# The second part of an encoder with features on the partitions and unsplit fp32 slabs as stationary operand

### What is the reference?

```python
for i in range(DEPTH):
    mod = (cond @ ada_w[i] + ada_b[i])[:, None, :]
    sh1, sc1, g1, sh2, sc2, g2 = jnp.split(mod, 6, axis=-1)
    h = modulate(rms_norm(x, norm_mix_g[i]), sh1, sc1)
    ...  # y: attention @ w_o (i = 0) or (b_gate * conv3(c_gate * u)) @ w_out (i = 1)
    x = x + g1 * y
    h = modulate(rms_norm(x, norm_ffn_g[i]), sh2, sc2)
    g, u = jnp.split(h @ ffn_w_in[i], 2, axis=-1)
    x = x + g2 * ((jax.nn.silu(g) * u) @ ffn_w_out[i])
return rms_norm(x, final_g)
```

### What does the change do?

In the whole second part features stand on the partitions. A slab is the stationary operand, unsplit, in two tiles of 64 columns, and the tokens move (66, or 64 in the last stages). The splits, the transposes and the broadcasts of the gates to rows are gone; the sums of squares are matmuls with a matrix of ones. The first part has 7 slab buffers instead of 6 and 2 buffers for high parts instead of 3; 13 more slab buffers join near its end. The tokens lie in class order in the first part. The first six of eight feature tiles of w_o are computed ahead of the last quarter's attention output, and the adaLN chunks that are used behind tile 40 stand half a slot earlier in the stream.

```diff
-RING, RING_MORE = 6, 5
-HI1, HI2 = 3, 2
+RING, MORE = 7, 13
+HI = 2
...
-SPLITS = [n for n in range(CONV_OUT) if n >= QKV_SLABS or STREAM[n][:2] in SPLIT_SLABS]
+SPLITS = [n for n in range(QKV_SLABS) if STREAM[n][:2] in SPLIT_SLABS]
...
+MORE_TIMES = (LAST_KEYS,) * 6 + (SLOTS - 1,) * 2 + (SLOTS - 0.3,) * 2 + (SLOTS,) * 3
...
-    return max(free, CHUNK_SLOT[c - HEAD_CHUNKS] - CHUNK_LEAD)
+    slot = CHUNK_SLOT[c - HEAD_CHUNKS]
+    return max(free, slot - CHUNK_LEAD) - (0.5 if slot >= QKV_TILES else 0)
...
-HIGHS_AT |= {QKV_TILES + 3: [WO], QKV_TILES + 4: [WO + 1, WO + 2]}
+AT["W"] = {QKV_TILES + 1: [WO, WO + 1], QKV_TILES + 2: [WO + 2], QKV_TILES + 3: [WO + 3]}
...
+        FREED = ((tile_done, LAST_KEYS),) * 6 + ((y_done, len(MIXES)),) * 2 + ((pv_done, QUARTERS),) * 2 + (
+            (mod_ready, JOBS * KT),) * 3
...
-                    w = slice(k * QF, k * QF + QF)
-                    if rows is NARROW:
-                        last = nc.tensor.matmul(ps[half(k % 2), f % FILL_BANKS, col:col + QF], parts[:, k, 0:m],
-                                                raw(n, w), start=(k < 2), stop=(k >= KT - 2))
-                    else:
-                        last = three(ps[rows, f % FILL_BANKS, col:col + QF], parts[:, k, 0:m], parts[:, k, m:2 * m],
-                                     hi(n, w), lo(n, w), k == 0, k == KT - 1)
+                for blk in (0, 1):
+                    for k in range(KT):
+                        if blk == 0 and ready is not None and k % per == 0:
+                            pe.wait_ge(ready[0], ready[1] + k // per + 1)
+                        for b in (0, 1):
+                            w = slice(k * QF + blk * P + b * DH, k * QF + blk * P + b * DH + DH)
+                            last = nc.tensor.matmul(ps[half(b), bank, blk * m:blk * m + m], raw(n, w), src[:, k, cols],
+                                                    start=(k == 0), stop=(k == KT - 1))
...
+                    for blk in range(KT):
+                        bank, c = DOWN_BANK + blk // 4, (blk % 4) * m
+                        for a in (0, 1):
+                            k = 2 * t + a
+                            for b in (0, 1):
+                                w = slice(a * D + blk * P + b * DH, a * D + blk * P + b * DH + DH)
+                                last = nc.tensor.matmul(ps[half(b), bank, c:c + m], raw(n, w), hid[:, k, cols],
+                                                        start=False, stop=(k == FT - 1 and blk % 4 == 3))
...
+                last.then_inc(x_upd, 1)
+
+            def norm(i):
+
+                cols = COLS[i]
+                m = cols.stop - cols.start
+                dve.wait_ge(x_upd, BEFORE[i] + GROUPS_OF[i])
+                g = aff if i < 3 else gain
+                halves = (slice(0, 4), slice(4, 8))
+                for k in halves:
+                    last = nc.vector.tensor_tensor(scaled[:, k, cols], x[:, k, cols], by_k(g, KT * (i + 1), k, m), ALU.mult)
+                link(last)
+                dve.wait_ge(std_ready, i + 1)
+                link(nc.vector.reciprocal(rstd[:, cols], std[:, cols]))
+                for k in halves:
+                    r = rstd[:, cols].unsqueeze(1).broadcast_to([P, 4, m])
...
+                    link(nc.vector.tensor_tensor(h[:, k, cols], scaled[:, k, cols], r, ALU.mult))
+                    nc.vector.tensor_tensor(h[:, k, cols], h[:, k, cols], by_k(modv, SHIFTS[i], k, m),
+                                            ALU.add).then_inc(h_ready, 1)
```

More of the change, by code:

```diff
@@ L117 @@
 SPLIT_SLABS = (("K", 1), ("K", 2))
-SPLITS = [n for n in range(CONV_OUT) if n >= QKV_SLABS or STREAM[n][:2] in SPLIT_SLABS]
+SPLITS = [n for n in range(QKV_SLABS) if STREAM[n][:2] in SPLIT_SLABS]
 SPLIT_NO = {n: i for i, n in enumerate(SPLITS)}
[L120 to L129, removed]
+COLUMN_BANKS = 4
 DOWN_BANK = 4
@@ L237, in release_time @@
     return last_tile(n)
+LAST_KEYS = QKV_TILES - 1
+MORE_TIMES = (LAST_KEYS,) * 6 + (SLOTS - 1,) * 2 + (SLOTS - 0.3,) * 2 + (SLOTS,) * 3
+assert len(MORE_TIMES) == MORE
 def raw_buffers():
     free = {k: k - RING for k in range(RING)}
-    free |= {k: QKV_TILES for k in range(RING, RING + RING_MORE - 1)}
-    free[RING + RING_MORE - 1] = SLOTS
-    free |= {k: release_time(CONV_OUT - 1) for k in range(RING + RING_MORE, RING + RING_MORE + HI1 + HI2)}
+    free |= {RING + i: time for i, time in enumerate(MORE_TIMES)}
     slots, before, uses, times, last = [], [], [], [], {}
@@ L550, in ada, with by_class, group, column_bank @@
             return raw1[:, HEAD_SLOTS[slot], a * D:a * D + D]
[L552 to L559, removed]
+        def by_class(t, m):
+            return t.rearrange("p (r m) -> p r m", m=m)
         def split(n):
             return n in SPLIT_NO
[L565 to L572, removed]
         def half(i):
             return slice(DH * i, DH * i + DH)
-        def cols_of(i):
-            return slice(HALF * i, HALF * i + HALF)
+        def group(i, g):
+            n = KT // GROUPS_OF[i]
+            return range(n * g, n * g + n)
+        def column_bank(n, first):
+            return (n - first) % COLUMN_BANKS
         ALL = slice(0, SLAB)
-        WIDE, NARROW = slice(0, T), slice(0, OWN)
+        FREED = ((tile_done, LAST_KEYS),) * 6 + ((y_done, len(MIXES)),) * 2 + ((pv_done, QUARTERS),) * 2 + (
+            (mod_ready, JOBS * KT),) * 3
         block = ctx.enter_context(nc.Block())
@@ L642, in highs @@
             def highs(upto):
-                for n in range(highs_done[0], min(upto + 1, CONV_OUT)):
+                for n in range(highs_done[0], upto + 1):
                     highs_done[0] = n + 1
@@ L744, in _ @@
                     take_turned(k)
-                if j == SLOTS - 1:
-                    for i in range(2):
-                        take_spread(0, i, SBANK + i)
                 for n in HIGHS_AT.get(j, ()):
@@ L833, in _, with square @@
[L833 to L846 removed]
+            def square(i):
+                for g in range(GROUPS_OF[i]):
+                    act.wait_ge(x_upd, BEFORE[i] + g + 1)
+                    ks = slice(group(i, g).start, group(i, g).stop)
+                    nc.scalar.activation(squares[:, ks, COLS[i]], x[:, ks, COLS[i]], ACT.Square).then_inc(sq_ready, 1)
+                act.wait_ge(ssq_ready, i + 1)
+                nc.scalar.activation(std[:, COLS[i]], ps[:, NORM_BANK, COLS[i]], ACT.Sqrt, bias=eps[:, 0:1],
+                                     scale=1.0 / D).then_inc(std_ready, 1)
@@ new lines, in gates @@
+            def gates(layer, first):
+                for i in range(PAIRS):
+                    n, c = first + 2 * i, layer * PAIRS + i
+                    act.wait_ge(tile_done, last_tile(n))
+                    if c >= 2:
+                        act.wait_ge(hid_ready, c - 1)
+                    cols = COLS[1 + 2 * layer]
+                    m = cols.stop - cols.start
+                    nc.scalar.activation(gate[:, c % 2, :, cols],
+                                         ps[:, column_bank(n, first), 0:2 * m].rearrange("p (a m) -> p a m", a=2),
+                                         ACT.Silu).then_inc(gate_ready, 1)
@@ L867, in _ @@
-            norm(3, NARROW, None, None)
+                act.wait_ge(tile_done, last_tile(n))
+                if i >= 2:
+                    act.wait_ge(cu_ready, i - 1)
+                nc.scalar.copy(ctok[:, i % 2, :, :], ps[:, column_bank(n, CONV_IN), 0:2 * T].rearrange(
+                    "p (a m) -> p a m", a=2)).then_inc(c_ready, 1)
+            square(2)
+            load_table(ACT.Silu)
+            gates(1, FFN_IN1)
+            load_table(ACT.Sqrt)
+            square(3)
         @block.vector
@@ L879, in lows @@
             def lows(upto):
-                for n in range(lows_done[0], min(upto + 1, CONV_OUT)):
+                for n in range(lows_done[0], upto + 1):
                     lows_done[0] = n + 1
@@ new lines, in by_k, with residual @@
+            def by_k(t, first, k, m):
+                return t[:, first + k.start:first + k.stop].unsqueeze(2).broadcast_to([P, k.stop - k.start, m])
+            def residual(i, g, bank):
+                cols = COLS[i]
+                m = cols.stop - cols.start
+                for c, k in enumerate(group(i, g)):
+                    last = nc.vector.scalar_tensor_tensor(out=x[:, k, cols], in0=ps[:, bank, c * m:c * m + m],
+                                                          scalar=modv[:, GATES[i] + k:GATES[i] + k + 1],
+                                                          in1=x[:, k, cols], op0=ALU.mult, op1=ALU.add)
+                last.then_inc(x_upd, 1)
@@ new lines, in gated @@
+            def gated(layer, first):
+                cols = COLS[1 + 2 * layer]
+                m = cols.stop - cols.start
+                for i in range(PAIRS):
+                    n, c = first + 2 * i + 1, layer * PAIRS + i
+                    dve.wait_ge(tile_done, last_tile(n))
+                    dve.wait_ge(gate_ready, c + 1)
```

(197 more changed lines are left out.)

484 lines of the change are left out of this document (118 added, 366 removed).

### What does the profiler show before the change?

One profiled execution on the slowest core, in us unless ns is written; L12 is line 12 of the kernel. 1 busy time (PEld: TensorE's weight loads), 2 busy tenths in 40 slices (PEclk: granted clock), 3 DMA queues, 4 the chain that ended last, 5 costly groups with the idle time before them and its releaser, 6 DMA issues.

```text
span 610.5 us, 11007 instructions; the slowest of 8 cores (596.6 to 610.5 us)
## 1 busy us (share of the span) xinstructions
PE 512.6 (84%) x4640; PEld 416.7 (68%) x4640; DVE 402.1 (66%) x642; ACT 221.0 (36%) x357; POOL 0.2 (0%) x4
## 2 busy tenths in 40 slices
PE   3228499799998999888986779999999899699962
PEld 1118388688887888767876769999856898466410
DVE  0896759496986688799442877878795895422203
ACT  4150121124113310413133746566684752233301
POOL 0000000000000000000000000000000000000000
PEclk9857698799889988989999888888889899799998
DMA  8999997986899889976699586999999599999992
GB/s 234 346 333 313 344 326 233 301 269 239 285 315 346 289 274 327 344 274 247 213 324 339 224 342 226 327 339 339 320 333 362 187 331 326 333 346 342 354 371 75
DMA packets 33483, 183.03 MB, mean 300 GB/s; under 512 B 4184, under 2 KB 4440, under 8 KB 17818
## 3 DMA queue, kind: packets, MB, share of 16 engines
q1 hardware_dynamic: 33434, 182.33, 87.4%
HBM read 182.05 MB, written 0.26 MB: 299 GB/s over the span
## 4 chain that ended last, share of the span: by engine, by line
PE 65%; DMA 14%; DVE 14%; issue 4%; ACT 2%; SPq 1%; DVEq 0%; ACTq 0%
PE ps L1252 12%; PE ps L1253 12%; PE ps L1254 11%; DMA ada_ring<-adaw 9%; PE ps L1349 8%; PE ps L1282 5%; DMA w_raw<-wstream 5%; PE ps L1224 4%; PE ps L1275 3%; PE ps L1293 2%; DVE w_lo L886 2%; DVE ada_ring L894 2%; PE ps L1240 2%; DVE w_raw L894 2%; PE ps L1184 2%
## 5 line engine op out<-in xcount | busy, mean ns | idle before, releaser
L894 DVE CUSTOM_DVE_ANT_0 ada_ring<-ada_ring,cond,ada_bias 128x1024 f32<-128x1024 f32 x88 | 109.9, 1282 | 45.0 <-DMA ada_ring<-adaw 44.3
L886 DVE TENSOR_TENSOR w_lo<-w_raw,w_hi 128x2048 fp32r<-128x2048 f32 x25 | 57.0, 2288 | 23.2 <-ACT w_hi L653 23.1
L1252 PE MATMUL ps<-w_hi,act_parts 128*66 128x256 f32 x184 | 55.1, 299 | 6.1 <-DVE w_lo L886 4.2
L1252 PE MATMUL ps<-h_hi,w_hi 128*128 128x512 f32 x128 | 54.2, 424 | 2.1 <-DVE rope_b L949 2.1
L1275 PE MATMUL ps<-h_near,w_raw 128*64 128x68 f32 x768 | 31.3, 249 | 29.5 <-DMA w_raw<-wstream 17.6
L1253 PE MATMUL ps<-w_hi,act_parts 128*66 128x256 f32 x184 | 54.7, 297 | 0.0
L653 ACT CAST w_hi<-w_raw 128x2048 fp32r<-128x2048 f32 x25 | 47.3, 1905 | 16.3 <-DMA w_raw<-wstream 14.9
L1253 PE MATMUL ps<-h_hi,w_lo 128*128 128x512 f32 x128 | 52.8, 412 | 0.0
L1254 PE MATMUL ps<-h_lo,w_hi 128*128 128x512 f32 x128 | 52.6, 411 | 0.0
L1254 PE MATMUL ps<-w_lo,act_parts 128*66 128x256 f32 x176 | 51.7, 294 | 0.0
L1275 PEld LDWEIGHTS ps<-h_near,w_raw 128*64 128x64 f32 x768 | 28.9, 159 | 33.2 <-issue 25.7
(11 more groups left out here) (144 smaller groups left out, 941.9 us busy)
## 6 DMA issues: line engine op xcount, KB each, us to landing
w_raw<-wstream SPq DMA_DIRECT2D x78, 1024.0 KB, 8.4
ada_ring<-adaw SPq DMA_DIRECT2D x88, 512.0 KB, 8.8
w_raw_more<-wstream SPq DMA_DIRECT2D x44, 1024.0 KB, 9.1
w_raw<-adaw SPq DMA_DIRECT2D x8, 512.0 KB, 17.9
x_all<-xT SPq DMA_DIRECT2D x4, 512.0 KB, 8.9
cond<-cb SPq DMA_DIRECT2D x1, 512.0 KB, 3.9
x_own<-xown SPq DMA_DIRECT2D x1, 264.0 KB
cos<-rope SPq DMA_DIRECT2D x1, 256.0 KB
```

Of the source, the lines that this page charges most:

```text
L886: nc.vector.tensor_tensor(lo(n, ALL), raw(n, ALL), hi(n, ALL).bitcast(F32), ALU.subtract).then_inc(lo_ready, 1)
L894: nc.vector.tensor_tensor_reduce(ada(c), ada(c), cond[:, :], 1.0, bias[:, m:m + 1], ALU.mult, ALU.add, modv[:, m:m + 1]).then_inc(mod_read ...
L1252: nc.tensor.matmul(out_, a_hi, b_hi, start=first, stop=False)
```

### How fast was the old version?

| | value |
|---|---|
| median of 2 runs | 611.7 us (610.48 to 612.92) |
| profiled execution | 612.29 us |
| span of its slowest core | 610.5 us (cores: 596.6 to 610.5) |
| PE busy | 512.6 us (84%) |
| PE weight loads busy | 416.7 us (68%) |
| DVE busy | 402.1 us (66%) |
| ACT busy | 221.0 us (36%) |
| DMA | 183.03 MB, mean 300 GB/s |

### Faster or slower?

The kernel now needs 2.5% more time.

The changed kernel takes 627.2 us (median of 9 runs, 625.5 to 628.7) against 612.1 us (median of 8 runs of the kernel before, on the same chips). The ratio is 1.0246, with a 95% interval of 1.0226 to 1.0267.

A forecast was written before the change was run, and what follows sets the result against it. The weight slab stream was taken to bound the second part: 300 us plus 276 us, less about 3 us for one more buffer, plus 11.6 us tail and 1.2 us for the median, gives 586 us; range 575 to 599 us.

The forecast's parts named there:

- what paces the second part: Second part: a slab costs TensorE 2.6 us, less than the stream's 3.1 us, so the stream sets the pace.
- The sum: Whole kernel: stream end at 573 us plus 11.6 us behind it gives 585 us, 586 with the median's 1.2 us.
- The rival that I named: Second part: a slab costs 3.0 us, TensorE bounds it, kernel about 620 us; no chance of its own given.
- the range: Kernel time: 575 to 599 us, 8 times in 10, leaning upward because TensorE might end at 583 us.
- The stream, buffers and splits: From 300 us, without splits: 94.7 MB at 343 GB/s, 20 buffers holding 60 us of stream, end at 573 us.
- The tail: Behind the last slab: its matmuls, residual, norm and store take 11.6 us, as in the kernel before.

### Why was the prediction wrong?

**The failed step: what paces the second part.** The prediction took a slab to cost TensorE 2.6 us by the query tiles of the first part, less than the stream's 3.1 us, so that the stream would set the end. The busy time was rather too high than too low: with the stream over, a slab takes TensorE about 2.1 us. What was put at nothing is that TensorE's instructions must themselves be loaded. A slab now has 128 of them (64 matmul records, each with a weight load), and the queue that loads instructions brought them in packets of 256, one each 6.9 us while the stream ran (29 packets in 200 us). Two slabs a packet are 3.5 us a slab, more than the stream's 3.1 us. This pace of the instruction supply is the main cause of the 15 us lost against the kernel before. From 290 us on TensorE stood idle for it in 24 stretches of 52.2 us in all in the matmuls by column slabs and in 5 of 11.1 us in the FFNs' output products, and each of 27 stops at 350 to 583 us ended 0.9 to 1.5 us after an instruction packet. TensorE was 18 slabs behind when the stream ended at about 583 us, and needed another 35 us for them.

Two runs show it from both sides. With the slab loads left out from the convolution on, under the same instructions, the stops vanished with the stream and the kernel took 564.5 us (one run). With all loads kept and the products turned round so that the tokens are stationary, a quarter of the instructions or fewer, it took 589.4 us, 4.4% less than the kernel before, with TensorE waiting for slabs. That second kernel leaves out the sums of two row halves and the transposes that the turned products need; it shows the cause, but its time is not that of a finished kernel.

**The sum.** It lacked 41 us: 586 against 627.2 us. The 18 slabs behind are 35 of them, the stream's later end (583 instead of 573 us) 10, and the shorter end of the kernel gave 5 back (7 us from TensorE's last slab to the end of the core's span, where 11.6 had been allowed). The last 1 us lies between that span and the median.

**The rival that I named had the size of the outcome but not its cause.** It said 3.0 us a slab and about 620 us, "by a lower granted clock and weight loads that don't hide". The clock did fall in some of the blocks of 256 instructions: it stood at 0.50 at 400 to 403 us and the block took 5.56 us, where the next one, at 1.00, took 3.97 us. But the next block came about 7 us after the last in either case, so while the stream ran the lower clock cost nothing in these lines. That the rival's number lies near the measured one is chance. Its 620 us would also have been within 2% of the kernel before, where I gave 9 in 100; what was measured is the outcome "slower by over 2%", to which I gave 3 in 100. The measured 627.2 us lies 28 us above the range.

**The stream, buffers and splits.** The prediction said that without the splits the stream would run freely and end at 573 us. Its rate at 360 to 380 us rose from 239 to 338 GB/s, as said. It ended at about 583 us in the changed kernel. There it moved only 306 GB/s at 520 to 560 us, in a part where its queue kept waiting for TensorE to free buffers: TensorE's backlog had used up most of the 20 buffers that were to keep the stream going. In the run with the products turned round, where TensorE kept up, the last slab landed at 579.3 us. The 343 GB/s that I took from 300 us on were too many: in that run it was 340 GB/s at 360 to 560 us and 331 at 300 to 340 us.

**The tail.** I left 11.6 us for what follows the last slab. In the run that waited for that slab it took from 579.3 to 587.8 us, 8.5 us. The two misses nearly cancel: for a kernel that is really paced by the stream, 589.4 us, the sum of 586 us is 3.4 us off, partly by luck.

**The range.** The prediction saw TensorE as near enough to matter and set the range 13 us above its forecast and 11 below, on the busy time alone. Nothing in it was worked out from the number of instructions, though the kernel before showed the signs, if weakly. Its instruction queue had 37 packets (the first line below), and TensorE had three stretches of over 1 us, 7.7 us in all, that ended 1.3 to 1.6 us after one of them. One is in the query tiles, after a packet that begins at 113.8 us and takes 0.9 us:

```profile
q8 instruction: 37, 0.61, 0.4%
...
116.05 2.00 PE L1275 MATMUL ps<-h_near,w_raw 128*64 128x68 f32 x43 [3.18 <-issue]
```

### What carries over to other kernels?

Beside a stream that fills the DMA engines, count instructions as a resource of their own: here 256 TensorE instructions came each 7 us, 27 ns an instruction, and weight loads and both passes of an fp32 matmul count. Work that is divided into smaller tiles can be as cheap in busy time and still be paced by this. The sign is idle time put down to issue after every 256 instructions, at a steady period, that ends just behind a packet of the instruction queue and is gone where the stream is over. To cut the count, let the longer operand move: 256 or 512 moving columns in place of 66 did the same products in a quarter of the instructions or fewer. What that orientation costs besides, in sums of row halves and transposes, is not in the 589.4 us.

### What did the runs show of the hardware?

- An instruction packet is short (16 KB, 1.0 us in the median of the changed kernel's 68), and TensorE went on about 1.4 us after it. The rest of the 6.9 us passes before the packet moves. Limiting the slab loads to two in flight didn't shorten it: 29 packets in 200 us with slabs landing after 19.3 us and after 6.9 us alike, and 628.4 us in all. With the stream gone, 29 packets came in 120 us and TensorE never stopped for them. What delays a packet among busy engines stays open.
- Fewer columns per instruction made the kernel slower. With 33 columns moving instead of 66, the granted clock stood at 0.50 for most of the second part instead of 0.88, and the kernel took 656.5 us, against 627.2 us. Why the clock stayed low is not shown. 128 matmul records took 7.1 us at that clock; half of it, 3.6 us as an estimate for the full clock, is only a tenth below the 3.97 us with 66 columns, so half the columns would save little at either clock.
- Stationary tiles of 128 fp32 columns cost 6.8 us a slab at a granted clock of 0.50, and the kernel took 935.2 us; two 64-column tiles at the full clock cost 2.1 us a slab. Half of 6.8 us, an estimate for the full clock, is still 3.4 us.
- The Trainium skill, page "TensorEngine Tiling (Array Packing)", section "When to Use Tiling", advises to swap the stationary and the moving operand, with column tiling, where no more than 64 columns move. The runs agree for the 64 to 66 columns here, though not by busy time, which is near the same either way (a slab 2.1 us with 64 columns moving, 1.9 us after the swap): turned so that the tokens are stationary, the kernel took 589.4 us instead of 627.2 us, by a quarter of the instructions or fewer, with the sums and transposes of the turned products left out.
